# Two lanes of chunks made four in the back of a gated delta rule layer, with one PSUM bank per lane

**Trace summary.** The page is one execution under the profiler, slowest core; times in us unless marked ns, Lnnn a source line. Parts: engine busy times, 40 slices in busy tenths (PEclk is TensorE's granted clock), DMA queues, the critical chain, the costliest instruction groups (busy, mean ns, idle before and its releaser), DMA issues. The chain is left out here.

```text
span 2935.7 us, 38956 instructions
## 1 busy us (share of the span) xinstructions
PE 2804.6 (96%) x14346; PEld 2405.9 (82%) x14346; DVE 1836.0 (63%) x3324; ACT 1211.0 (41%) x2137; POOL 668.7 (23%) x403
## 2 busy tenths in 40 slices
PE   7999999999999999998999999899888989999998
PEld 5789568799999999997888888788777767888887
DVE  5435644479979998567788887635934554444442
ACT  4433643333238777233333333467434443222222
POOL 0013210024323343555233232143122210000000
PEclk9999999999999999999999999999999999999999
DMA  3211112444357999999999999487365441322232
GB/s 130 86 43 61 67 51 94 164 147 139 124 167 260 368 340 342 345 381 360 349 361 353 361 364 346 150 248 224 106 208 144 137 144 57 115 100 89 97 108 72
DMA packets 273356, 572.34 MB, mean 195 GB/s; under 512 B 46048, under 2 KB 154464, under 8 KB 263616
## 3 DMA queue, kind: packets, MB, share of 16 engines
q1 hardware_dynamic: 232960, 426.31, 43.1%
q0 software_dynamic: 36864, 134.23, 11.8%
q10 hardware_dynamic: 3392, 9.96, 1.0%
HBM read 486.38 MB, written 84.02 MB: 194 GB/s over the span
## 5 line engine op out<-in xcount | busy, mean ns | idle before, releaser
L44 PE MATMUL gla_to_pe_ps<-hh,pe_uh 128*128 128x384 f32 x1024 | 349.5, 341 | 11.7 <-issue 7.7
L46 PE MATMUL gla_to_pe_ps<-hh,pe_ul 128*128 128x384 f32 x1024 | 343.9, 336 | 0.0
L45 PE MATMUL gla_to_pe_ps<-hl,pe_uh 128*128 128x384 f32 x1024 | 343.9, 336 | 0.0
L44 PE MATMUL gla_to_pe_ps<-pe_vh,pe_whi 128*128 128x512 f32 x768 | 300.3, 391 | 7.4 <-DVE pe_vl L1877 7.4
L46 PE MATMUL gla_to_pe_ps<-pe_vh,pe_wlo 128*128 128x512 f32 x768 | 299.9, 391 | 0.0
L45 PE MATMUL gla_to_pe_ps<-pe_vl,pe_whi 128*128 128x512 f32 x768 | 299.9, 391 | 0.0
L1702 POOL DMA_INDIRECT pe_gu<-in_u_rows,pe_urow x128 | 200.7, 1568 | 273.7 <-DVE pe_gu L1838 261.9
L1712 POOL DMA_INDIRECT pe_gv<-in_v_w,pe_vrow x128 | 160.4, 1253 | 330.9 <-DVE pe_acc L1847 311.1
L44 PEld LDWEIGHTS gla_to_pe_ps<-hh,pe_uh 128*128 128x128 f32 x1024 | 193.5, 189 | 13.7 <-issue 13.4
L1645 ACT ACTIVATE pe_whi<-pe_hw 128x768 fp32r<-128x768 f32 x64 | 54.2, 846 | 341.3 <-PE gla_to_pe_ps L46 296.8
L45 PEld LDWEIGHTS gla_to_pe_ps<-hl,pe_uh 128*128 128x128 f32 x1024 | 193.6, 189 | 0.3
(11 more groups left out here) (607 smaller groups left out, 6789.7 us busy)
## 6 DMA issues: line engine op xcount, KB each, us to landing
pe_first_u<-in_u_w SPq DMA_DIRECT2D x128, 512.0 KB, 6.0
pe_v_raw<-in_v_w SPq DMA_DIRECT2D x128, 512.0 KB, 8.0
hidden_scratch<-pe_hs SPq DMA_DIRECT2D x64, 384.0 KB, 7.5
gate_scratch<-pe_stage SPq DMA_DIRECT2D x48, 512.0 KB, 9.8
pe_hw<-hidden_scratch SPq DMA_DIRECT2D x64, 384.0 KB, 4.8
pe_gate<-gate_scratch SPq DMA_DIRECT2D x64, 384.0 KB, 5.6
gf_raw<-in_gdn_w SPq DMA_DIRECT2D x16, 1024.0 KB, 7.0
gb_pk<-pk_scratch SPq DMA_DIRECT2D x64, 256.0 KB, 2.7
```

The lines of the kernel that those rows point to most:

```text
L44: pe.matmul(out, lh, rh, start=start, stop=False)
L45: pe.matmul(out, lh, rl, start=False, stop=False)
L46: return pe.matmul(out, ll, rh, start=False, stop=stop)
```

**Old kernel.**

| | us |
|---|---|
| median of 3 runs | 2934.7 (2933.71 to 2934.93) |
| the profiled execution's own time | 2937.48 |
| its span in the trace | 2935.7 |
| PE busy over the span | 2804.6 (96%) |
| mean granted TensorE clock | 0.986 |
| the stage `gdn_back`, from its first matmul to the first of the next stage | 2144.4 to 2392.2 |

**Reference program.**

```python
def step(s, xs):
    q_c, k_c, u_c, w_c, qk_c, sd_c = xs
    v_new = u_c - einsum('bhck,bhkv->bhcv', w_c, s)
    o_c = einsum('bhck,bhkv->bhcv', q_c, s) + einsum('bhij,bhjv->bhiv', qk_c, v_new)
    s = s * sd_c[..., None, None] + einsum('bhck,bhcv->bhkv', k_c, v_new)
    return s, o_c
...
gate = silu(z.reshape(bsz, t, GDN_V_HEADS, GDN_HEAD_V))
o = rms_norm(o, norm_w) * gate
return o.reshape(bsz, t, GDN_V) @ w_out
```

**Modification.** Four lanes, the z steps dealt out anew, one bank per lane.

- Four lanes of two rounds each take the place of two lanes of four. Lanes 2 and 3 run four chunks behind lanes 0 and 1, so a list of 64 *slots*, one chunk of one lane each, has both pairs in slots 8 to 55 and one pair alone in the first and last eight.
- On PE the parts of a chunk are spread over slots: in the middle, slot `s` does `carry(s)`, the first half of `spread(s - 2)`, `solve(s - 1)`, its z steps, and the second half of `spread(s - 2)`. In the first and last eight slots `solve(s)` and `spread(s - 1)` stand there.
- All of a lane's results (`bx`, `bv`, `bd`) lie in one bank. The two halves of a spread, on rows 0 to 63 and 64 to 127, write the same bank; the second waits for the first (`d0_ok`), and they are no longer issued back to back. `bd` takes the place of `bx`, so `solve`, which comes ahead of the spread, now waits for ACT's `carried` (`q_ok`).
- z steps: 4 in each of the 16 outer slots, in the middle one a slot and none in every sixth; 104 again.
- `og` and `gz` have a buffer for every head, laid in the space of `oth` and `otl`, so the gates and outputs wait for no earlier head; `pt` has two buffers; 12 packet buffers; `at` one per lane, `ub` ten instead of six.
- Turns stand in the list `TURNS`; heads 6 and 7 are turned in the tail. In the tail head 5's second `join` is on DVE and its low part on POOL, which before had the low part of one head there and now has up to three.
- POOL's wait for `vb_out` moves to ACT, ahead of gate 10; POOL clears eight `ub` buffers instead of four; SP loads z tile 4 ahead of the small loads.

```diff
         def bv(l):
-            return ps[:, 2 + l, 0:P]
+            return ps[:, l, 2 * P:3 * P]
...
         def bd(l, a):
-            return ps[:, 2 + l - 2 * a, (1 + a) * P:(2 + a) * P]
+            return bx(l, a)
...
+        ALONE, END = 2 * LAG, SLOTS - 2 * LAG
+        FILL = [4 if s < ALONE or s >= END else int(s % 6 != 5) for s in range(SLOTS)]
+        TURNS = [ALONE + 4 * t + 3 for t in (5, 6, 7, 8, 9, 10)] + [END - 3, END - 2] + [END + t for t in (4, 5, 6, 7)]
...
-                    if g % NCH:
-                        pe.wait_ge(r_ok[l], nth(g))
+                    if chunk(s):
+                        pe.wait_ge(r_ok[l], nth(s))
+                        pe.wait_ge(q_ok[l], nth(s))
                         rhs = r[l][:]
...
-                def spread(l, g):
-                    pe.wait_ge(vn_ok[l], g + 1)
-                    if g % NCH < NS:
-                        if nth(g):
-                            pe.wait_ge(q_ok[l], nth(g))
-                        for a in range(2):
-                            last = pe.matmul(bd(l, a), slot(l, g)[rows[a], GDN_KD], vn[l][rows[a], g % B, :], start=True, stop=True)
-                        last.then_inc(d_ok[l], 1)
+                def spread(s, a):
+                    l, g = lane(s), step(s)
+                    if a == 0:
+                        pe.wait_ge(vn_ok[l], g + 1)
+                    if chunk(s) < NS:
+                        if a:
+                            pe.wait_ge(d0_ok[l], nth(s) + 1)
+                        pe.matmul(bd(l, a), slot(s)[rows[a], GDN_KD], vn[l][rows[a], g % B, :], start=True,
+                                  stop=True).then_inc((d0_ok, d_ok)[a][l], 1)
+                    if a and ends(s):
+                        within(s)
...
+                    carry(s)
+                    for b in spread_in(s):
+                        spread(b, 0)
...
+                    for b in solved_in(s):
+                        solve(b)
+                    for _ in range(fill):
+                        next(ahead)
...
+                    if ALONE <= s < END:
+                        for b in spread_in(s):
+                            spread(b, 1)
+                    if s in TURNS:
+                        turn(TURNS.index(s) // 2, TURNS.index(s) % 2, corners_to(s))
...
                 for s in range(SLOTS):
+                    rest(s)
...
+                    if corner_of(s) is not None and place(s) == (3 if s >= ALONE else 1):
+                        merge(corner_of(s))
+                    for b in range(s):
+                        if ends(b) and s == spread_at(b) + 1 and b != END - 3:
+                            total(b)
...
+                    if ALONE <= s < END:
+                        for b in spread_in(s):
+                            state(b)
```

More of the change, by code:

```diff
@@ L2596, in gdn_back @@
         pk_in = [ph.sem(f"pk_in{u}") for u in range(NR)]
[L2597 to L2601, removed]
+        at_in = [ph.sem(f"at_in{l}") for l in range(LANES)]
@@ L2602, in gdn_back @@
+        ub_in = [[first.ub_in[l] if u == 0 and l < 2 else ph.sem(f"ub_in{u}{l}") for u in range(len(ub[l]))] for l in range(LANES)]
+        x_ok, r_ok, t_ok, vn_ok, d0_ok, d_ok, s_ok, q_ok = (
+            [ph.sem(f"{n}{l}") for l in range(LANES)] for n in "x_ok r_ok t_ok vn_ok d0_ok d_ok s_ok q_ok".split())
+        NS, LAST = NCH - 1, ROUNDS * NCH
+        SLOTS, NM, LAG = LAST * LANES, LANES * LAST // B, B
+        BO, BZ, BT = 4, 5, 7
         full = [P, NCH, P]
-        BO, BZ, BT = 4, 5, 7
@@ L2620, in burst, with lane, time, step @@
-        def burst(l, g):
-            return 2 * (g // B) + l
+        fresh_ub = [(0, 1), (1, 1), (2, 0), (3, 0), (0, 2), (1, 2), (2, 1), (3, 1)]
+        def lane(s):
+            return turns[s][1]
+        def time(s):
+            return turns[s][0]
+        def step(s):
+            return time(s) - LAG * (lane(s) // 2)
+        def place(s):
+            return sum(time(b) == time(s) for b in range(s))
+        def chunk(s):
+            return step(s) % NCH
+        def head(s):
+            return LANES * (step(s) // NCH) + lane(s)
@@ L2816, in corner @@
                     last.then_inc(m1_ok, 1)
[L2818 to L2831 removed]
+                for n in range(2):
+                    corner(n)
+                    gate(n)
@@ L2832, in _ @@
+                for s in range(SLOTS):
+                    if s == END:
+                        fresh(s - 1)
+                    if corner_of(s) is not None and place(s) == (2 if s >= ALONE else 0):
+                        corner(corner_of(s))
+                    carried(s)
+                    for b in solved_in(s):
+                        fresh(b)
                     for f in range(2, 2 * KH):
-                        if g == min(z_end[f] + 1, LAST - 1):
+                        if s == z_end[f] + 1:
+                            if f == 10:
+                                for b in range(2):
+                                    act.wait_ge(first.vb_out[b], 16 * (KH // 2))
@@ L2968, in _ @@
+                for s in range(SLOTS - 2, SLOTS):
+                    total(s)
+                join(KH - 3, 1)
+                mean(3)
+                inverse(3)
+                for h in range(KH - 2, KH):
+                    scale(h)
+                for h in range(KH - 2, KH):
                     for half in range(2):
-                        join(l, STEPS - 1, half)
+                        join(h, half)
                 for half in range(2):
                     cut = slice(half * T // 2, (half + 1) * T // 2)
-                    dve.wait_ge(hi_ok, HEADS + half)
@@ L3016, in carry, with solve @@
                     for a in range(2):
                         part = slice(GDN_QK.start + 2 * (1 - a) * C, GDN_QK.start + 2 * (1 - a) * C + P)
-                        last = pe.matmul(bx(l, a), slot(l, g)[:, part], S[l][:, a, :], start=True, stop=True)
+                        last = pe.matmul(bx(l, a), slot(s)[:, part], S[l][:, a, :], start=True, stop=True)
                     last.then_inc(x_ok[l], 1)
-                def solve(l, g):
+                def solve(s):
+                    l, g = lane(s), step(s)
```

602 lines of the change are left out of this document (295 added, 307 removed).

**Estimate beforehand.** PE, busy 96% of the span, was taken to bound the kernel by its work and waits. Terms -26.2 + 34.0 + 9 - 0.7 gave +16 us on the 2934.7 median: 2950.8, range 2928 to 2958.

**Effect.** Change in run time: +0.64%.

| | before | after |
|---|---|---|
| median of the runs, us | 2934.81 (2933.71 to 2936.68) | 2956.54 (2954.28 to 2958.24) |
| ratio | | 1.0064, 95% interval 1.0051 to 1.0076 |
| the profiled execution's own time | 2937.48 | 2954.28 |
| its span | 2935.7 | 2952.5 |

The prediction was slower, 2950.8 in a range of 2928 to 2958. The sign, the size and the place are as forecast. Between the two profiled executions lie 16.8 us; between the medians 21.7 (95% interval 15 to 22), because the profiled run of after is the fastest of its four and that of before lies above its median.

What follows compares the result with a forecast made beforehand.

Steps and rivals of the forecast that it cites:

- Halves apart: PE in the loop: 56 pairs become 110 half-height visits, 54 more at the pair's full price of 0.63 us: +34.0 us.
- Rival 1: PE in the loop: lone halves cost only their two records, 54 for 12.1 us; faster, 2929 to 2923; 12%.
- rival 2: PE in the loop: visits at 0.42 us (+22.7), new waits 3 to 9; small loss or none, 2933.5 to 2939.5; 16%.
- Stalls removed: PE in the loop: 17 us of named waits, restarts after them and low-clock stretches can all go: -26.2 us.
- the chain of 2.56: Middle slots of the loop: `rest`, `carried` and `fresh` are over 2.56 us after `carry` starts, within a slot of 2.6.
- New waits: PE in the loop: `within` for `total` 5.5 us, short slots 1.5, pile-ups on DVE 2: +9, ends 3 and 14.
- Tail: After the loop: the last square ends some 0.7 us earlier and all behind it: -0.7, gone if POOL's low part is late.
- Edits at nothing: Loads, z tile 4, POOL's extra clearings and the moved `vb_out` wait cost nothing; a failed cover would cost 1 to 3 us.
- Sum: Whole kernel: -26.2 + 34.0 + 9 - 0.7 = +16 us, on the median of 2934.7.
- The lower bound of +7: Whole kernel: low end of the forecast's bounds, +7 to +21 us, held at 65%.
- the upper end of the new waits: PE in the loop: 14 us, with short slots and pile-ups on DVE (the last two parts of the new waits) threefold.

Runs made afterwards that it cites:

- the split in before: The kernel before with only the second half of each spread moved behind the solve that follows it, making 112 lone halves: 2968.93 us, ratio 1.0112.
- the padded run: The changed kernel with K zero-padded so spreads are full height, packets of two lanes loaded together by three transfers: 2923.42 us, ratio 0.9959 to before.
- the last run: The changed kernel with padded K, paired loads, `total` first, head 5's low part held until `scale` is done, own buffer for head 7: 2917.54 us, ratio 0.9930.
- the run with four transfers: The changed kernel with K zero-padded for full-height spreads, each packet loaded by four transfers in place of one, 9 buffers: 2958.34 us, ratio 1.0069.
- the run with shared visits: The changed kernel with the next chunk's first half directly behind the previous chunk's second half in slots 9 to 55: 2937.91 us, ratio 1.0001.

**Why the prediction was right, step by step.**

- **Halves apart, +34.0.** Confirmed in kind and nearly in size. A lone half holds PE as the pair does (0.32 in, 0.42 held). Where PE does not wait a visit costs 0.61, and 54 are 33 us; at the average that the split in before measured, 54 x 0.53 to 0.58 = 29 to 31. So the term was 1 to 5 too large. The prediction looked for all 110 behind a z step, where 34 are; that cost it nothing, since the way in is some 0.1 longer than at full height behind a z step (0.32 against 0.23) and behind 128 columns (0.21 against 0.11) alike. Rival 1, a half at the price of its records (12.1), is refuted by that run and by the rows of the timeline; rival 2's lower end (22.7) is too low.
- **Stalls removed, -26.2.** The 17 us named are gone to the last one. What went in all is only worked out from the rest: halves + 8.5 (waits now) - 16.1 (loop) is 25 with 33 for the halves and 22 to 23 with 30. So the term was 1 to 4 too large; that its error and that of the halves cancel is no finding, since one is worked out from the other. And that PE waits so little in after hangs on the halves, which slow it down. The prediction counted the chain of 2.56 against a slot of 2.6, in which two halves stand; with a spread at full height the slot is 2.6 - 2 x 0.63 + 0.45 = 1.8. In the padded run PE waits 17.1 us, as long as the 17.5 of before. The three old waits stay away there too, but others take their place: 8.1 of `within` for `total`, 4.5 of `solve` for `carried`, 3.2 ahead of `turn`.
- **New waits, +9.** Measured 8.5, and where it was said: `within` for `total` 6.9 (5.5 forecast), the longest 2.0 (2.1 forecast). Of the other 3.5 that were forecast, for short slots and pile-ups on DVE, 0.7 shows, in the wait for `fresh`; 0.9 ahead of `turn` was not forecast. So the parts are less exact than the sum. That this wait sat in DVE's order and nowhere else is shown by the run with `total` first.
- **Tail, -0.7.** This step failed: +2.0. The gain is there but smaller, `mean` begins 2.53 us after the loop's end instead of 2.94. What I missed lay in front of me: I had put POOL's low part of head 5 beside DVE's `scale` and asked only if it would be *late*. Whether two engines slow each other when they run side by side I did not ask. In before they already did: L2973, two instructions of 128x512, takes 3.02 us beside the POOL instruction of the earlier trace rows, while L2962 with 128x1024 took 1.23 alone. The run without POOL's instruction gives back 1.7 of the 2.7 by which the term was off and shows the two `scale` at their old 2.36. They account for 2.15 of the 2.7 (4.51 - 2.36), the smaller gain ahead of `mean` for 0.3. L2973 in before:

```profile
2388.19 3.02 DVE L2973 TENSOR_TENSOR otl<-z_raw,oth 128x512 fp32r<-128x512 f32 x2
```

- **Edits at nothing** held: no wait for a packet, an `rc`, a z tile or `vb_out` stands among PE's waits.
- **Sum.** +16.1 in the loop against 34.0 + 9 - 26.2 = 16.8 forecast, +16.8 on the span against +16. That the span agrees to 0.8 us is partly luck: the tail's 2.7 met a loop 0.7 below its forecast and 1.3 us in after's favour outside both. The median came out 5.7 above the forecast, within the range and 1.4 below its upper end. The lower bound of +7 follows from none of the prediction's sums: with new waits of 3 its own terms give +10. And 14 for the upper end of the new waits is 16 by its own words (5.5 + 3 x 3.5).

**What to carry to other kernels.**

Before two small matmuls that share a trip to half height are pulled apart to shorten a chain, price the trip: here 0.53 to 0.61 us each, in all more than the stalls that it was to remove, and a full-height spread padded with zeros did away with it. Waits that a slow engine hides come out when it gets faster: count a chain against the slot that you want, not the one that you have. When a bound engine is relieved, look at once at the queue that pays for it (SP's issues, ACT's copies): two of three ways in four lanes lost all or about half of the gain there. And a step of one engine that comes to lie beside another engine's must be checked for what the two share, not only for its time of arrival.

**What the runs showed of the hardware that I had not expected.**

- **VectorE and GpSimd took turns in the tail.** The second `scale` of after took 3.37 us instead of 1.22 (the line's eight instructions range from 1224 to 3368 ns). The starts fit an exclusive hold, as far as POOL's spans, which are rough, can tell: the first `scale` from 2397.45, POOL's instruction drawn from 2397.94 to 2400.87 with its usual 2.35 counted from the end of that first one (2398.6), the second `scale` done at 2401.96, 1.1 us after POOL's end. L2973 in before fits it too: done at 2391.21, 1.16 us after POOL's end at 2390.05, where as much work takes 1.23 alone. The `join` instructions, one of whose inputs lies in PSUM, show no such stretch: in the last run four of them take 1.73 us (from 2368.66) beside POOL's low part (2368.33 to 2370.68), and four take 1.73 in the run where that low part is left out. The last run still pays once: DVE's last two instructions of the tail take 3.02 us beside POOL's low part.
  The Trainium skill, SBUF — State Buffer, section Who interferes with whom, states this rule: a VectorE instruction with two SBUF inputs contends with a GpSimd instruction that reads SBUF, and the port pair that the two share is an exclusive lock. The trace agrees, 4.51 against 2.36 us. Had I applied it to the tail, the term would have been about -0.7 + 2.35 = +1.65, against the +2.0 measured.
- **A part of a packet cost its issuing queue more than the whole**: the parts of 32, 64 and 96 KB in the run with four transfers each follow one another at 0.64 us, while the packet of 256 KB in one piece takes 0.33 in the median of after. So the size does not set this price; what does, no run here shows. Cutting a load in four cost nothing in bytes and some 140 us of SP.
- **The granted clock differs between variants of one loop.** After has 1.00 in it, before 0.98, and the variants in which PE waited more 0.96 to 1.00. The shortfall lies in single stretches at the lower level, 1.2 GHz, here in the run with shared visits (windows of 10 us, columns as above). PE stood still for 0.7 us of the first and 1.1 of the second of these windows; but after keeps 1.00 in windows with more idle time than that (2.7 of the 10 us from 2298), so these rows do not tell what makes the clock fall:

```profile
2248.00:2258.00 10.00, 9.29 (x63) 7.36 (x62) 7.46 (x22) 7.85 (x27) 3.42 (x2) 1.00 0.64 172
2258.00:2268.00 10.00, 8.94 (x54) 7.65 (x54) 5.30 (x15) 4.92 (x20) 0.00 (x0) 0.83 0.44 122
2268.00:2278.00 10.00, 9.83 (x73) 8.15 (x69) 6.17 (x20) 4.22 (x14) 0.00 (x0) 1.00 0.44 110
```

- **A lone half's way in.** The prediction weighed the rule that a change of tiling mode drains the array (the Trainium skill, TensorEngine Tiling (Array Packing), Key Properties). The trace of after agrees with it for halves that no other half precedes: 0.32 from the z step's last matmul to the half, where full height follows after 0.23, and 0.21 from a record of 128 columns, where full height follows after 0.11.
